# Attention tails by token tile: early transposition of tile 0, branch projections tile by tile

**Profiler page.** How to read it: one execution, slowest core, us unless ns; L and a number is a source line. 1 busy time by engine, 2 the same in 40 slices (tenths; PEclk the granted TensorE clock), 3 DMA queues, 4 the chain that set the end, 5 groups by cost and what they waited for, 6 DMA issues and landing times.

```text
span 2524.7 us, 29446 instructions
## 1 busy us (share of the span) xinstructions
PE 2419.3 (96%) x11422; PEld 1992.2 (79%) x11422; DVE 1708.7 (68%) x1501; ACT 1420.4 (56%) x1353; POOL 8.7 (0%) x12
## 2 busy tenths in 40 slices
PE   7899999998999999999999999989989999998998
PEld 5688888787787878787878787867878888786887
DVE  5555655844888888888888888866456556645655
ACT  4444444543677677777777777755644444553542
POOL 1000000000000000000000000000000000000000
PEclk9999999998999999999999999999999999998999
DMA  6354554423798989998989898845325544433552
GB/s 247 125 190 169 200 183 167 170 82 140 266 352 337 352 338 346 340 352 337 352 326 354 336 343 336 341 178 200 117 100 183 183 184 183 167 117 125 184 190 110
DMA packets 81538, 587.17 MB, mean 233 GB/s; under 512 B 9169, under 2 KB 9169, under 8 KB 10801
## 3 DMA queue, kind: packets, MB, share of 16 engines
q1 hardware_dynamic: 80736, 582.39, 62.0%
q0 software_dynamic: 720, 3.64, 0.4%
HBM read 584.94 MB, written 1.05 MB: 232 GB/s over the span
## 4 chain that ended last, share of the span: by engine, by line
PE 89%; DVE 5%; ACT 3%; issue 2%; DMA 1%; DVEq 0%; SPq 0%; ACTq 0%
PE U L1405 13%; PE Y L1405 13%; PE U L1407 13%; PE U L1406 13%; PE Y L1407 13%; PE Y L1406 13%; PE Y L1618 2%; PE Y L1752 1%; PE T L1645 1%; ACT w_hi L759 1%; DVE w_lo L859 1%; PE T L1551 1%; PE T L1828 1%; PE U L1633 1%; ACT w_hi L551 1%
## 5 line engine op out<-in xcount | busy, mean ns | idle before, releaser
L859 DVE TENSOR_TENSOR w_lo<-raw,w_hi 128x2048 fp32r<-128x2048 f32 x215 | 491.2, 2290 | 249.4 <-ACT w_hi L551 249.2
L1405 PE MATMUL U<-w_hi,x_hi 128*128 128x512 f32 x1520 | 598.2, 394 | 13.0 <-DVE x_lo L903 7.9
L1407 PE MATMUL U<-w_lo,x_hi 128*128 128x512 f32 x1520 | 593.2, 390 | 0.0
L1406 PE MATMUL U<-w_hi,x_lo 128*128 128x512 f32 x1520 | 592.6, 390 | 0.0
L551 ACT ACTIVATE w_hi<-raw 128x2048 fp32r<-128x2048 f32 x215 | 411.6, 1921 | 263.5 <-PE Y L1407 162.3
L1234 DVE TENSOR_TENSOR w_lo<-arena,w_hi 128x2048 fp32r<-128x2048 f32 x192 | 438.1, 2292 | 101.2 <-ACT w_hi L759 101.2
L759 ACT ACTIVATE w_hi<-arena 128x2048 fp32r<-128x2048 f32 x192 | 367.2, 1917 | 120.3 <-PE Y L1407 66.2
L1405 PE MATMUL Y<-w_hi,t_hi 128*128 128x512 f32 x1000 | 399.2, 399 | 16.0 <-DVE t_lo L1254 14.6
L1407 PE MATMUL Y<-w_lo,t_hi 128*128 128x512 f32 x1000 | 392.9, 393 | 0.0
L1406 PE MATMUL Y<-w_hi,t_lo 128*128 128x512 f32 x1000 | 392.0, 392 | 0.0
L1234 DVE TENSOR_TENSOR w_lo<-raw,w_hi 128x2048 fp32r<-128x2048 f32 x144 | 329.0, 2292 | 43.0 <-ACT w_hi L759 42.9
(11 more groups left out here) (217 smaller groups left out, 1797.6 us busy)
## 6 DMA issues: line engine op xcount, KB each, us to landing
arena<-in_w_expert SPq DMA_DIRECT2D x192, 1024.0 KB, 5.2
raw<-in_w_expert SPq DMA_DIRECT2D x144, 1024.0 KB, 5.0
raw<-in_w_layer SPq DMA_DIRECT2D x126, 1024.0 KB, 4.8
raw<-in_w_first SPq DMA_DIRECT2D x89, 1024.0 KB, 4.9
arena<-in_mem SPq DMA_DIRECT2D x2, 1024.0 KB, 4.8
arena<-in_gv POOLq DMA_DIRECT2D x1, 1536.0 KB, 13.5
h<-in_x SPq DMA_DIRECT2D x1, 1024.0 KB, 5.3
out<-xr SPq DMA_DIRECT2D x2, 512.0 KB, 2.6
```

What stands on the lines that cost most here:

```text
L859: dve.tensor_tensor(w_lo[:, s, :], raw[:, s, :], w_hi[:, s, :].bitcast(F32), ALU.subtract).then_inc(lo_ready, 1)
L1405: pe.matmul(acc, a_hi, b_hi, start=first, stop=False)
L1406: pe.matmul(acc, a_lo, b_hi, start=False, stop=False)
L1407: return pe.matmul(acc, a_hi, b_lo, start=False, stop=last)
```

**Old kernel.**

| | before |
|---|---|
| time, median of 3 (lowest, highest) | 2535.98 us (2531.3, 2536.2) |
| the profiled execution's own time | 2526.44 us |
| its span | 2524.7 us |
| TensorE matmul busy | 2419.3 us (96%) |
| TensorE weight load busy | 1992.2 us (79%) |
| VectorE busy | 1708.7 us (68%) |
| ScalarE busy | 1420.4 us (56%) |
| mean granted TensorE clock | 0.984 |
| chain that ended last, by engine | PE 89%, DVE 5%, ACT 3%, issue 2%, DMA 1% |
| HBM traffic | 232 GB/s over the span |

**Computes.**

```python
# first block, mixer_b: causal attention with forget gates, 16 heads of 64
p = jax.nn.softmax(logits, axis=-1)
o = o * jax.nn.sigmoid(gate)          # gate: half of x @ w_in
h = h + o @ w_out
# hybrid_layer, twice
gates = jax.nn.sigmoid(z[..., o3:].reshape(B, S, N_BRANCH, D_MODEL))
o_a, o_b, o_m = ...                   # widths 128, 384, 256
y = (gates[:, :, 0] * (o_a @ w_pa) + gates[:, :, 1] * (o_b @ w_pb)
     + gates[:, :, 2] * (o_m @ w_pm))
x = x + y @ w_o
# mixer_a, where one line moves
v = jnp.einsum('gij,bcjgd->bcigd', w, v) + b_spatial.T[None, None, :, :, None]
return (u * v.reshape(B, S, A_HALF)) @ w_out
```

**Change tried.** Attention output of tile 0 is turned into PSUM banks Y0, Y1 beside the last item (`turn_o0`) and split there (`split_o0`). In the first attention one gate half stays for the last item (`BESIDE1`), its weights are converted by a new list (`AHEAD1`), and tile 0's output gate moves one item earlier. In the hybrid layers only tile 1 is turned after the items; the six branch parts run for tile 0 and then for tile 1, gating follows tile by tile, and the first half of the rows of `y` is turned before tile 1's last two parts. On VectorE one `ahead` of the weight conversion now stands in front of the spatial stage.

```diff
+KB = 6
+BRANCH = [0, 2, 2, 1, 1, 1]
...
-BESIDE1 = [[0], [1], [2], [3], [4, 5], [6, 7], []]
+BESIDE1 = [[0], [1], [2], [3], [4, 6], [5], [7]]
+AHEAD1 = [("bi", 2, 0), ("bi", 2, 0), ("bi", 2, 1), ("bi", 2, 1), ("bi", 3, 0), None, None]
...
+        def branch_banks(br):
+            return {0: [Y[:, 0, :], Y[:, 1, :]], 2: [U[:, 0, :], U[:, 1, :]], 1: [Y[:, 2, :], Y[:, 3, :]]}[br]
...
+            def split_o0(dest, chunks, l=None):
+                act.wait_ge(o0_turned, 1 if l is None else l + 2)
+                for g in range(2):
+                    k = slice(4 * g, min(4 * g + 4, chunks))
+                    n = k.stop - k.start
+                    act.activation(dest[:, k, 0:P], Y[:, g, 0:n * P].rearrange("p (k n) -> p k n", k=n),
+                                   ACT.Copy).then_inc(o0_hi, 1)
...
+                    if i + 1 == len(items):
+                        split_o0(*((x_hi, KC) if l is None else (t_hi, 6)), l)
...
-                if i in (-1, 3, 5):
-                    evac_part(QKVG[{-1: 5, 3: 6, 5: 7}[i]], side)
-                if BESIDE1[i + 1]:
-                    u = BESIDE1[i + 1][-1] // 2
-                    ahead(("bi", 2 + u // 2, u % 2))
+                if i in (-1, 3):
+                    evac_part(QKVG[{-1: 5, 3: 6}[i]], side)
+                if i == 4:
+                    act.wait_ge(bi_tile0, 1)
+                    act.activation(gate_t[:, 0, BANK:2 * BANK], side[0], ACT.Sigmoid,
+                                   scale=late("KV", 0)).then_inc(gate_tile0, 1)
+                if AHEAD1[i + 1]:
+                    ahead(AHEAD1[i + 1])
             softmax(ITEMS1, beside1)
-            split_rows("oT", x_hi, None)
+            ahead(("bi", 3, 1))
+            act.wait_ge(unit_used, used(("bi", 3, 1)))
+            act.activation(gate_t[:, 1, BANK:2 * BANK], side[1], ACT.Sigmoid, scale=late("KV", 1)).then_inc(proj_out, 1)
+            split_rows("oT", x_hi, None, start=2)
...
+            ahead(("au", 0, 1))
...
-                if BESIDE1[i + 1]:
-                    u = BESIDE1[i + 1][-1] // 2
-                    ahead(("bi", 2 + u // 2, u % 2))
-                if i == N_I1 - 1:
+                if AHEAD1[i + 1]:
+                    ahead(AHEAD1[i + 1])
+                if i == N_I1 - 2:
                     dve.wait_ge(o_done, o_no(0))
-                    dve.wait_ge(proj_out, proj(("bi", 3)))
+                    dve.wait_ge(proj_out, proj(("bi", 2)))
+                    dve.wait_ge(gate_tile0, 1)
                     output_gate(0)
             softmax(ITEMS1, beside1, finish1)
             dve.wait_ge(o_done, o_no(1))
+            dve.wait_ge(proj_out, proj(("bi", 3)))
             output_gate(1)
-            split_rows("oT", x_hi, x_lo, None)
+            ahead(("bi", 3, 1))
+            split_rows("oT", x_hi, x_lo, None, start=2)
...
-                sums_Y = lambda t, n: Y[:, 2 * t + n, :]
-                sums_UT = lambda t, n: (U, T)[t][:, n, :]
+                def branch_sums(br, t):
+                    if (br, t) == (1, 1):
+                        dve.wait_ge(unit_used, used(("pj", 2), l))
+                    else:
+                        dve.wait_ge(pj_sums, pj_no(br, t, l) - l)
+                    gate_branch(br, t, lambda t, n: branch_banks(br)[n]).then_inc(branch, 1)
+                def two_branches(t):
+                    dve.wait_ge(branch, pj_no(2, t, l))
+                    order(dve.tensor_tensor(xr[:, t, :], gat[:, t, 0:D], gat[:, t, 2 * D:3 * D], ALU.add))
+                def all_branches(t):
+                    branch_sums(1, t)
+                    dve.wait_ge(branch, pj_no(1, t, l))
+                    dve.tensor_tensor(xr[:, t, :], xr[:, t, :], gat[:, t, D:2 * D], ALU.add).then_inc(xr_ready, 1)
+                dve.wait_ge(proj_out, proj(("in", NQ + GATES[-1]), l))
+                branch_sums(0, 0)
                 ahead(("pj", 0), l)
-                dve.wait_ge(proj_out, proj(("in", NQ + GATES[-1]), l))
-                dve.wait_ge(unit_used, used(("pj", 0), l))
-                for t in range(NT):
-                    last = gate_branch(0, t, sums_Y)
-                last.then_inc(branch, 1)
-                dve.wait_ge(pj_sums, l * 2 + 1)
-                for t in range(NT):
-                    last = gate_branch(2, t, sums_UT)
-                last.then_inc(branch, 1)
-                dve.wait_ge(branch, l * 4 + 2)
-                for t in range(NT):
-                    last = dve.tensor_tensor(xr[:, t, :], gat[:, t, 0:D], gat[:, t, 2 * D:3 * D], ALU.add)
-                order(last)
-                for t in range(NT):
-                    if t == 0:
-                        dve.wait_ge(pj_sums, l * 2 + 2)
-                    else:
-                        dve.wait_ge(unit_used, used(("pj", 2), l))
-                    gate_branch(1, t, sums_Y).then_inc(branch, 1)
-                    dve.wait_ge(branch, l * 4 + 3 + t)
-                    dve.tensor_tensor(xr[:, t, :], xr[:, t, :], gat[:, t, D:2 * D], ALU.add).then_inc(xr_ready, 1)
+                branch_sums(2, 0)
+                two_branches(0)
+                all_branches(0)
+                branch_sums(0, 1)
+                branch_sums(2, 1)
                 ahead(("pj", 1), l)
-                split_rows("yT", x_hi, x_lo, None, l)
+                two_branches(1)
+                split_rows("yT", x_hi, x_lo, None, l, groups=2)
+                all_branches(1)
                 ahead(("pj", 2), l)
+                split_rows("yT", x_hi, x_lo, None, l, start=2)
...
+            def turn_o0(chunks, l=None):
+                pe.wait_ge(*((xr_ready, xr_no("O0")) if l is None else (o_done, o_no(0, l))))
+                for c in range(chunks):
+                    last = pe.transpose(Y[:, c // 4, c % 4 * P:(c % 4 + 1) * P], xr[:, 0, c * P:(c + 1) * P], ident)
+                last.then_inc(o0_turned, 1)
...
+                    else:
+                        turn_o0(KC if l is None else 6, l)
...
-                    beside_half(("bi", 2 + u // 2), u % 2, t, t_hi, t_lo)
+                    beside_half(("bi", 2 + u // 2), u % 2, t, t_hi, t_lo, signal=bi_tile0 if n == 6 else None)
             softmax(ITEMS1, lambda tile: v_t[:, tile[2], tile[3][1] * HD:(tile[3][1] + 1) * HD], beside1)
-            pe.wait_ge(o_done, o_no(1))
-            o_tile = lambda t: pe.wait_ge(xr_ready, xr_no(("O0", "O")[t]))
-            turn_first("oT", xr, o_tile)
-            out_moved("bo", "oT", xr, o_tile, lambda: turn_first("nM", h, h_tile("B")))
+            pe.wait_ge(o0_done, o0_no())
+            o_tile = lambda t: pe.wait_ge(xr_ready, xr_no("O"))
+            out_moved("bo", "oT", xr, o_tile, lambda: turn_first("nM", h, h_tile("B")), beside_first=True)
...
-                pe.wait_ge(xr_ready, xr_no("O2", l))
-                turn_pairs("oT2", xr, 3, l)
+                for g, n in ((2, 4), (3, 2)):
+                    bank = fill(("oT2", g), l)
+                    for i in range(n):
+                        c = (4 * (g - 2) + i) * P
+                        last = pe.transpose(bank[:, i * P:(i + 1) * P], xr[:, 1, c:c + P], ident)
+                    last.then_inc(t_filled, 1)
                 gates_half(2 * (2 * NG) - 1)
-                pe.wait_ge(t_done, filled(("oT2", 2), l))
+                y_rows = lambda t, l=l: pe.wait_ge(xr_ready, xr_no(("Y0", "Y")[t], l))
                 def branch_part(kc, t):
                     u, q = ("pj", kc // 2), kc % 2
+                    br = BRANCH[kc]
                     s = unit_slot(UNITS[u])
                     tok = slice(t * P, (t + 1) * P)
+                    first, last_part = BRANCH.index(br) == kc, kc + 1 == KB or BRANCH[kc + 1] != br
+                    if t == 0 and q == 0:
+                        pe.wait_ge(lo_ready, used(u, l))
+                    if t == 1 and first:
+                        pe.wait_ge(branch, pj_no(br, 0, l))
                     for n in range(2):
                         w = slice(q * D + n * BANK, q * D + (n + 1) * BANK)
-                        acc = (U, T)[t][:, n, :] if kc in (1, 2) else Y[:, 2 * t + n, :]
-                        last = products(acc, t_hi[:, kc, tok], t_lo[:, kc, tok], w_hi[:, s, w], w_lo[:, s, w],
-                                        kc in (0, 1, 3), kc in (0, 2, 5))
-                    return last
-                pe.wait_ge(lo_ready, used(("pj", 0), l))
-                for kc in (1, 0):
-                    if kc == 0:
+                        last = products(branch_banks(br)[n], t_hi[:, kc, tok], t_lo[:, kc, tok], w_hi[:, s, w], w_lo[:, s, w],
+                                        first, last_part)
+                    if t == 1 and q == 1:
+                        last.then_inc(unit_used, 1)
+                    elif last_part:
+                        last.then_inc(pj_sums, 1)
+                pe.wait_ge(o0_done, o0_no(l))
+                for kc in range(KB):
+                    if kc == 3:
                         pe.wait_ge(proj_out, proj(("in", NQ + GATES[-1]), l))
```

(80 more changed lines are left out.)

**After the run.** Change in run time: -1.3%.

| | before | after |
|---|---|---|
| time, median of 4 and 4 | 2533.64 us | 2500.47 us (2498.85 to 2501.96) |
| the profiled execution's own time | 2526.44 us | 2500.79 us |
| its span | 2524.7 us | 2499.0 us |
| TensorE matmul busy | 2419.3 us | 2411.1 us |
| mean granted TensorE clock | 0.984 | 0.988 |

The ratio is 0.9869, interval 0.9852 to 0.9886: 1.3% faster, 33 us by the medians. A fourth time of the kernel before, 2530.94 us, puts its median at 2533.64 us in place of the 2535.98 us of three. In the later comparisons its medians were 2531.7 us, which makes the gain 31 us.

The account below looks back on a forecast made before the run. TensorE alone was taken to set the end, waiting in attention-stage tails for VectorE chains. Gains of 7 + 22 + 4 = 33 us were cut to 30, as hidden waits partly move elsewhere: 2506 us, range 2494 to 2519.

Parts of the forecast that it names:

- first attention 7: First attention's tail: 3.7 us of wait, 2 us beside the last item, 2.4 us of half clock, less 1 us: 7 us.
- layers 22: Tails of the two layers: working token tile by token tile gains 11 us each, 14.5 us less 3 us left.
- spatial stage 4: Spatial stage: a 2.21 us weight split moves ahead of the stage, a 1.3 us gating before it still overlapped: 4 us.
- The step that failed: Each layer's tail: VectorE gates tile 0 while TensorE multiplies tile 1, leaving only tile 1's sum and a late weight split.
- 2.2 us that would be left: Each layer's tail: a late weight split of 2.2 us, which with tile 1's sum would remain; 3 us taken as left.
- 5.5 + 4.2 = 9.7 us as waits: Each layer's tail: TensorE's waits from 1878.7 to 1884.23 us and from near 1890 to 1894.37 us.
- 3 us as left: Each layer's tail: what remains of 14.5 us, tile 1's sum and a late weight split, so 11 us gained.
- Half clock, counted as 2.4 us behind each wait: Attention and layer tails: 12 output products behind a wait run 0.20 us slower each, 0.43 in place of 0.23 us.
- 3.7 us from the last values to the first product: First attention: output products wait from 586.1 to 589.83 us; with tile 0 turned and split early they begin at once.
- 2 us beside the last item: First attention: 2 us counted as gain beside the last item, where tile 0 would be turned and split.
- the 1 us taken off for it: First attention: 1 us deducted for a new wait on the second weight unit's split.
- The counter-case: Layers: weight slots released only by tile 1's products delay output weights' conversions; new waits eat the gain, near 2540 us.

**Why the prediction was right in time, and where its reason was not.**

The forecast was 2506 us (2494 to 2519), a gain of 30 us out of a sum of 33 (first attention 7, layers 22, spatial stage 4); 2500.5 us was measured. **The main cause is that TensorE waits less for VectorE in three kinds of tails (in the tail of a layer 3.9 us in place of the 8.2 us of the two long waits), and no longer runs at half clock behind those waits; in the layers, where 20.7 of the 32.3 us lie, the largest part, 9.5 to 16.0 us by the run from which it is read, hangs on the place of one weight conversion in VectorE's queue, and less on the order by token tile.** That the sum came so near 32.3 us is partly luck: the attention was taken 1.6 us and the layers 1.3 us too high, the spatial stage 2.2 us too low.

- *Layers, forecast 22 us by working tile by tile: the size was right (20.7 us), the reason in the main wrong.* With the conversion of the second output weight unit alone moved between the splits of tile 0 and tile 1, and the projections left in the old order, the kernel before fell from 2531.7 to 2518.0 us. In the changed kernel, moving it back cost 10.7 us (2511.2 us), while giving up the order by tile cost 3.3 us (2503.8 us). The step that failed is the one that credited the whole gain to VectorE gating tile 0 while TensorE multiplies tile 1; the conversion stood in the sum only as 2.2 us that would be left. The order by tile does go with a shorter first wait (4.4 us with the old order, 0.5 us in the changed kernel), but brings a new wait of 2.3 us, so that little is left of it; and a second conversion, of 2.2 us, moved with it and was not tried alone. The sum also took 5.5 + 4.2 = 9.7 us as waits, of which TensorE stood idle for 8.2 us, and 3 us as left, where 3.9 us were. The trace of before had the sign: VectorE idle for 6.15 us until 1890.83, then tile 1's split, and only then, at 1892.1, a conversion whose high part ScalarE had finished at 1875.3 (1873.35 + 1.92). VectorE ran them in the order of the program, so ready work stood behind a split whose input was not there. The Trainium skill, "PSUM — Partial Sum Buffer", section "Engine vs sequencer instructions", says "ScalarE/VectorE/GpSimdE queues are strict FIFO"; the trace agrees, with 6.15 us of idling in front of ready work.
- *Half clock, counted as 2.4 us behind each wait: right, and missed in one place.* With extra matmuls in the layers' two waits, and no wait taken away, the kernel before fell by 9.5 us to 2522.1 us and the products behind the waits came at 0.23 us instead of 0.43. So about half of a gain like that of the layers (20.7 us) can be had from the clock alone. In the spatial stage the forecast of 4 us took only the wait, a conversion of 2.2 us and a gating of 1.3 us (3.5 us, rounded up); moving that conversion ahead of the stage, and nothing else, shortened the stage by 6.2 us, from 30.2 us at a granted clock of 0.94 to 24.0 us at 1.00.
- *First attention, forecast 7 us: mis-sized.* The trace gives 5.4 us, and putting that stage back lengthened it by 4.9 us (the kernel by 7.0 us, 2507.5 us). The term that failed is the wait: 3.7 us from the last values to the first product was taken whole, and 2 us beside the last item besides. But that stretch holds the turn of tile 0 (1.09 us), which is still done, only earlier; the waits were 0.9 + 1.6 + 1.1 = 3.6 us, and a new one of 1.1 us stands for the next unit's conversion, close to the 1 us taken off for it.
- *The counter-case, that weight slots released only by tile 1's products make conversions late, and new waits with half clock eat the gain: new waits came, small ones.* One wait of 2.3 us for the second projection unit is new in each layer. It is not owed to a slot released late: ScalarE had written the unit's high part at 1850.0, and VectorE was idle for 2.75 us before it gated tile 0's first branch at 1857.44, and made the conversion only behind that. The slots did come free later (ScalarE stood idle for 10.5 us until 1869.58, when it could write the first output unit's high part), but TensorE's waits behind that were no longer than 0.5 and 1.1 us. The clock did not fall behind these waits: 1.00 from 1755.8 to 2245.6 us, which holds one layer's tail. Making the second projection unit's low part ahead of that gating was not tried.

**What to carry to other kernels.**

Where one engine both prepares weights and finishes rows, look in the trace for its idle time just in front of work that was already ready, and move that work up before reordering anything larger; here one line was worth some 10 to 16 us and a reordering of the whole stage 3 to 7 us. Price a wait of TensorE with the products behind it, since they may run at half clock: the two waits of a layer's tail cost 8.2 us themselves and about 5 us more behind them. To tell the order from the conversions that moved with it, undo each alone.

**What the runs showed of the hardware.**

The same wait was followed by half clock in one run and not in the other. At the end of an expert TensorE waits 1.82 us for the last split; TensorE in time, before and then after (idle time in brackets):

```profile
766.96 0.49 PE L1405 MATMUL Y<-w_hi,t_hi 128*128 128x512 f32 x1 [1.82 <-DVE t_lo L1254]
```

```profile
757.97 0.66 PE L1453 MATMUL Y<-w_hi,t_hi 128*128 128x512 f32 x1 [1.82 <-DVE t_lo L1294]
```

The granted clock over the 5 us there was 1.00 before (767.3 to 772.3 us) and 0.66 after (757.9 to 762.9 us). Such dips stand at 4 places of the expert stage in the profile of before and at 7 in that of after; at 1.7 us each (5 us at 0.66) the three more make about the 5.2 us by which the stage is longer. With the stage's code the same, it took 990.4 us in that one profile of before and 993.4 to 996.6 us in the profiles of the eight other kernels. That is most of why the spans of the two profiles differ by 25.7 us and the medians by 33: the profiled execution of before, 2526.4 us, is at the low end of its kernel's times (2526.3 to 2536.3 us). The Trainium skill, "TensorE: Matmul & The Clock Gate", section "What's actually happening", knows two clocks, 1.2 and 2.4 GHz; the rows agree with matmuls of 512 columns 0.43 and 0.23 us apart. The length of the wait alone does not tell: in the layer's tail of the kernel after, products came 0.23 to 0.24 us apart behind a wait of 2.29 us. What decides whether a wait of 1.82 us is followed by the lower clock was not tested.
